# Next item's up projection ahead of the down projection in a hybrid encoder trunk with mixture of experts

### What is the reference?

```
def mixer_block(x, ...):
    h = rms_norm(x, norm_g)
    xa, ba, ca, val_b, gate_b, uv_c, gate_logits = jnp.split(h @ w_in, SPLITS, axis=-1)
    y_a = (ba * depthwise_conv(ca * xa, conv_a)) @ w_a_out                     # 3 taps
    z = depthwise_conv(val_b * sigmoid(gate_b), conv_b)                        # 31 taps
    y_b = silu(layer_norm(z, ln_b_g, ln_b_b)) @ w_b_out
    u, v = jnp.split(gelu(uv_c), 2, axis=-1)
    v = einsum(w_s, layer_norm(v, ln_c_g, ln_c_b)) + b_s                       # by chunks of 128
    y_c = (u * v) @ w_c_out
    g = sigmoid(gate_logits)
    return (g[0] * y_a + g[1] * y_b + g[2] * y_c) @ w_o

x = x + mixer_block(x, ...)
h = rms_norm(x)
# top group of 4, then the two best of its 8 experts, with weights w
x = x + sum over the two experts e of w * ((silu(h @ w1[e]) * (h @ w3[e])) @ w2[e])
out = rms_norm(x, norm_final)
```

### What was edited?

TensorE's program in the expert stage is turned: the up projection of item n+1 is issued before the down projection of item n, and the transposes of item n's activation stand in the middle of that up projection. ScalarE's order follows, and GpSimd fetches ahead of storing. Slots without a token keep an index out of bounds, so that the indirect DMA is to leave them out, both in gathering and in scattering; the half-full items' own path goes. In the mixer the second half of the additions to `z_sum` stands behind the splits of stage A1, the portions of taps are larger, and a split on GpSimd is made in four pieces.

```diff
-TAPS_IN_B, TAPS_IN_C, TAPS_IN_A = 13, 142, 1
+LO_PIECES = 4
+TAPS_IN_B, TAPS_IN_C, TAPS_IN_A = 13, 150, 2
...
-        ys = nc.dram_tensor("ys", [2 * T + RUN * SLOTS, D], F32, kind="Internal").ap()
+        ys = nc.dram_tensor("ys", [2 * T, D], F32, kind="Internal").ap()
...
+            def act_T(s, n):
+                pe.wait_ge(S["eact_ready"], n + 1)
+                for c in range(2):
+                    last = nc.tensor.transpose(st[s][:, c * P:(c + 1) * P], eact[s][:, c * P:(c + 1) * P], ident)
+                last.then_inc(S["eactT_ps"], 1)
+
-            def up(s, w):
+            def up(s, w, before):
                 for k in range(K):
                     for j in range(2):
                         last = nc.tensor.matmul(mm[s][0][j * SLOTS:(j + 1) * SLOTS, :], xgT[:, k, s * SLOTS:(s + 1) * SLOTS],
                                                 ew13[w][:, k, j, :], start=(k == 0), stop=(k == K - 1))
                     if k == K // 2 - 1:
                         last.then_inc(S["m13_half"], 1)
+                        if before is not None:
+                            act_T(1 - s, before)
                 last.then_inc(S["m13_done"], 1)
...
+            up_item(0, 0, None)
+            last_pair = pe.value_load(tab[0:1, T_N + 1:T_N + 2], min_val=PAIRS_MIN - 1, max_val=ITEMS // 2 - 1)
+            with pe.Fori(0, last_pair) as i:
+                up_item(2 * i + 1, 1, 2 * i)
+                pe.wait_ge(S["xg_ld"], i * 32 + 64)
+                rows_T()
+                down_item(2 * i, 0)
+                pe.wait_ge(S["xgT_ready"], i + 2)
+                up_item(2 * i + 2, 0, 2 * i + 1)
+                down_item(2 * i + 1, 1)
+            n = pe.snap(last_pair * 2)
+            up_item(n + 1, 1, n)
+            rows_in = pe.snap(last_pair * 32 + 64)
+            pe.wait_ge(S["xg_ld"], rows_in)
+            rows_T()
+            down_item(n, 0)
+            act_T(1, n + 1)
+            down_item(n + 1, 1)
...
             def split(p, s):
                 pool.wait_ge(S["w_hi_ready"], p + 1)
-                TTo(w_lo[s][:, :, :, :], w_raw[s][:, :, :, :], w_hi[s][:, :, :, :].bitcast(F32),
-                    ALU.subtract).then_inc(S["w_lo_ready"], 1)
+                for k in range(0, K, K // LO_PIECES):
+                    at_k = slice(k, k + K // LO_PIECES)
+                    last = TTo(w_lo[s][:, :, at_k, :], w_raw[s][:, :, at_k, :],
+                               w_hi[s][:, :, at_k, :].bitcast(F32), ALU.subtract)
+                last.then_inc(S["w_lo_ready"], 1)
...
             with pool.Fori(0, 4) as i:
                 for s in range(2):
                     split(2 * i + (PA1 + 2 + s), s)
-                pool.wait_ge(S["zb_conv"], i + 5)
-                pool.wait_ge(S["zsum_done"], i + 5)
-                TTo(z_sum[:, :], z_sum[:, :], zb[:, ds(i + 4, 1), :], ALU.add).then_inc(S["zsum_done"], 1)
+            for m in range(4, K):
+                pool.wait_ge(S["zb_conv"], m + 1)
+                pool.wait_ge(S["zsum_done"], m + 1)
+                TTo(z_sum[:, :], z_sum[:, :], zb[:, m, :], ALU.add).then_inc(S["zsum_done"], 1)
...
-            def fetch_rows(s, rows):
+            def fetch_rows(s):
                 nc.gpsimd.indirect_dma_start(
-                    xg[s * SLOTS:s * SLOTS + rows, :], None, hs[:, :],
-                    bass.IndirectOffsetOnAxis(ap=next_rows[s][0:rows, :], axis=0),
-                    bounds_check=T - 1).then_inc(S["xg_ld"], 16)
+                    xg[s * SLOTS:(s + 1) * SLOTS, :], None, hs[:, :],
+                    bass.IndirectOffsetOnAxis(ap=next_rows[s][:, :], axis=0),
+                    bounds_check=T - 1, oob_is_err=False).then_inc(S["xg_ld"], 16)
...
+                for j in range(2):
+                    nc.gpsimd.indirect_dma_start(
+                        ys_halves, bass.IndirectOffsetOnAxis(ap=item_rows[s][:, j:j + 1], axis=0),
+                        ey[s][j * SLOTS:(j + 1) * SLOTS, :], None,
+                        bounds_check=4 * T - 1, oob_is_err=False).then_inc(y_st[s], 16)
...
+            nc.gpsimd.memset(xg[:, :], 0.0).then_inc(S["xg_clear"], 1)
...
             with pool.Fori(0, pairs) as i:
+                fetch_pair(i + 2)
                 store(2 * i, 0)
-                fetch_pair(i + 2)
                 store(2 * i + 1, 1)
```

More of the change, by code:

```diff
@@ L179, in build @@
         row_x = small_tile("row_x", [P, RUN], U32)
-        reach = small_tile("reach", [P, E])
-        lessf = small_tile("lessf", [P, RUN])
-        less = small_tile("less", [P, RUN], I32)
         item_rows = [small_tile(f"item_rows{s}", [SLOTS, 2], U32) for s in range(2)]
@@ L233, in build @@
             rows_ready x_rows y_rows x_fetch y_store w_hi_half hp_hi_ready hp_lo_ready gate_scaled
-            value_scaled""".split()
+            value_scaled xg_clear""".split()
         S = {n: sem(n) for n in names}
@@ L487, in _ @@
             pe.wait_ge(S["tab_ready"], 1)
-            pairs = pe.value_load(tab[0:1, T_N:T_N + 1], min_val=PAIRS_MIN, max_val=ITEMS // 2)
             pe.sem_inc(S["m13_half"], 1)
@@ L528, in by_buffer, with up_item, down_item @@
                         products(s, 2)
+            def up_item(n, s, before):
+                turn = pe.value_load(tab[0:1, ds(n + T_TURN, 1)], min_val=16, max_val=16 * TURNS)
+                turn13 = pe.snap(turn * 2)
+                buf = pe.value_load(tab[0:1, ds(n + T_BUF, 1)], min_val=0, max_val=RING - 1)
+                by_buffer(buf, turn13, w13_ld, lambda s, w: up(s, w, before), s)
+            def down_item(n, s):
+                turn = pe.value_load(tab[0:1, ds(n + T_TURN, 1)], min_val=16, max_val=16 * TURNS)
+                buf = pe.value_load(tab[0:1, ds(n + T_BUF, 1)], min_val=0, max_val=RING - 1)
+                pe.wait_ge(S["eactT_ready"], n + 1)
+                by_buffer(buf, turn, w2_ld, down, s)
@@ L530, in _ @@
             pe.wait_ge(S["xg_ld"], 32)
             rows_T()
[L532 to L550, removed]
+            pe.wait_ge(S["xgT_ready"], 1)
@@ L715, in _, with up_sigmoid, copy_T, copy_y @@
             act.wait_ge(S["rows_stored"], 16 * TT)
-            pairs = act.value_load(tab[0:1, T_N:T_N + 1], min_val=PAIRS_MIN, max_val=ITEMS // 2)
-            def item(s, n, stored):
+            def up_sigmoid(n, s):
                 act.wait_ge(S["m13_done"], n + 2)
                 A(esig[s][:, :], mm[s][0][:, 0:FF // 2], ACT.Sigmoid).then_inc(S["esig_ready"], 1)
+            def copy_T(n, s):
                 act.wait_ge(S["eactT_ps"], n + 1)
                 A(eactT[s][:, :, :].rearrange("p a b -> p (a b)"), st[s][:, 0:2 * P], ACT.Copy).then_inc(S["eactT_ready"], 1)
+            def copy_y(n, s, stored):
                 if stored is not None:
@@ L727, in item @@
                 A(ey[s][:, :], mm[s][1][:, :], ACT.Copy).then_inc(S["y_copied"], 1)
-            for s in range(2):
-                item(s, s, None)
-            with act.Fori(1, pairs) as i:
-                for s in range(2):
-                    item(s, 2 * i + s, 32 * i)
+            up_sigmoid(0, 0)
+            for n in range(2):
+                copy_T(n, n)
+                up_sigmoid(n + 1, 1 - n)
+                copy_y(n, n, None)
+            last_pair = act.value_load(tab[0:1, T_N + 1:T_N + 2], min_val=PAIRS_MIN - 1, max_val=ITEMS // 2 - 1)
+            with act.Fori(1, last_pair) as i:
+                for s in range(2):
+                    copy_T(2 * i + s, s)
+                    up_sigmoid(2 * i + (s + 1), 1 - s)
+                    copy_y(2 * i + s, s, 32 * i)
+            n = act.snap(last_pair * 2)
+            stored = act.snap(last_pair * 32)
+            copy_T(n, 0)
+            up_sigmoid(n + 1, 1)
+            copy_y(n, 0, stored)
+            copy_T(n + 1, 1)
+            copy_y(n + 1, 1, stored)
             for t in range(TT):
@@ L825, in _ @@
                     split(2 * i + (PGC + 2 + s), s)
-            def half_empty(n):
-                return pool.value_load(less[0:1, ds(n, 1)], min_val=0, max_val=1) == 1
-            def fetch_rows(s, rows):
+            def fetch_rows(s):
                 nc.gpsimd.indirect_dma_start(
-                    xg[s * SLOTS:s * SLOTS + rows, :], None, hs[:, :],
-                    bass.IndirectOffsetOnAxis(ap=next_rows[s][0:rows, :], axis=0),
-                    bounds_check=T - 1).then_inc(S["xg_ld"], 16)
+                    xg[s * SLOTS:(s + 1) * SLOTS, :], None, hs[:, :],
+                    bass.IndirectOffsetOnAxis(ap=next_rows[s][:, :], axis=0),
+                    bounds_check=T - 1, oob_is_err=False).then_inc(S["xg_ld"], 16)
             def rows_of(n, s):
@@ L843, in fetch_pair @@
             def fetch_pair(i):
-                short = [half_empty(2 * i + s) for s in range(2)]
                 pool.wait_ge(S["xgT_ps"], i)
@@ L848, in fetch_pair @@
                     rows_of(2 * i + s, s)
[L849 to L859, removed]
+                    fetch_rows(s)
             def store(n, s):
-                short = half_empty(n)
```

(13 more changed lines are left out.)

### What did one profiled run look like?

One profiled execution on the slowest core, in us unless ns is written; L12 is line 12 of the kernel. 1 busy time (PEld: TensorE's weight loads), 2 busy tenths in 40 slices (PEclk: granted clock), 3 DMA queues, 4 the chain that ended last, 5 costly groups with the idle time before them and its releaser, 6 DMA issues.

```text
span 1250.0 us, 14433 instructions
## 1 busy us (share of the span) xinstructions
PE 1091.0 (87%) x4836; PEld 683.4 (55%) x4837; DVE 472.0 (38%) x701; ACT 286.6 (23%) x361; POOL 428.9 (34%) x293
## 2 busy tenths in 40 slices
PE   4899999994999999999999288889888888888870
PEld 2788888883878888888876123223333322333220
DVE  5898997345257426631112620010011001001104
ACT  5322333221345333432231201011010100100002
POOL 3244555443567234443441122222222222222220
PEclk9999999997999999999999689999999999999995
DMA  6122222220232133222256679999999999999975
GB/s 217 40 104 92 102 101 101 101 101 34 90 112 101 68 138 124 83 100 101 101 219 288 266 295 403 401 400 407 413 403 387 403 404 413 402 409 411 407 301 210
DMA packets 30951, 289.18 MB, mean 231 GB/s; under 512 B 4672, under 2 KB 4816, under 8 KB 11344
## 3 DMA queue, kind: packets, MB, share of 16 engines
q1 hardware_dynamic: 25056, 271.03, 55.0%
q0 software_dynamic: 5872, 17.85, 4.0%
HBM read 278.25 MB, written 10.62 MB: 231 GB/s over the span
## 4 chain that ended last, share of the span: by engine, by line
PE 82%; DVE 6%; DMA 5%; issue 3%; ACT 3%; SPq 0%; POOL 0%; POOLq 0%; DVEq 0%; ACTq 0%
PE mm L502 19%; PE mm L329 16%; PE mm L330 16%; PE mm L331 16%; PE mm L511 11%; DMA ew<-in_w 3%; PE st L547 1%; DVE eup L1289 1%; DVE eact L1291 1%; ACT esig L720 1%; ACT eactT L722 1%; DVE hp_lo L917 1%; PE st L434 1%; DVE x_tok L1300 1%; DMA w_raw<-in_stream 1%
## 5 line engine op out<-in xcount | busy, mean ns | idle before, releaser
L748 POOL TENSOR_TENSOR w_lo<-w_raw,w_hi 128x2048 fp32r<-128x2048 f32 x55 | 255.3, 4643 | 275.0 <-ACT w_hi L562 275.0
L502 PE MATMUL mm<-ew,xgT 128*64 128x512 f32 x1152 | 258.2, 601 | 5.4 <-DMA ew<-in_w 3.7
L329 PE MATMUL mm<-h_hi,w_hi 128*128 128x512 f32 x608 | 239.3, 394 | 19.8 <-issue 15.9
L330 PE MATMUL mm<-h_lo,w_hi 128*128 128x512 f32 x608 | 238.5, 392 | 0.0
L331 PE MATMUL mm<-h_hi,w_lo 128*128 128x512 f32 x608 | 238.2, 392 | 0.0
L1289 DVE TENSOR_TENSOR eup<-mm,esig 128x256 f32<-128x256 f32 x36 | 15.3, 425 | 438.1 <-ACT esig L720 438.1
L502 PEld LDWEIGHTS mm<-ew,xgT 128*64 128x64 f32 x1152 | 86.0, 139 | 171.5 <-issue 165.2
L511 PE MATMUL mm<-ew,eactT 128*64 128x512 f32 x576 | 148.2, 662 | 28.6 <-ACT eactT L722 28.6
L982 DVE SCALAR_TENSOR_TENSOR tr<-zb_pad,par,tr 128x512 f32<-128x512 f32 x232 | 155.8, 748 | 0.0
L329 PEld LDWEIGHTS mm<-h_hi,w_hi 128*128 128x128 f32 x608 | 115.2, 189 | 45.9 <-issue 21.5
L330 PEld LDWEIGHTS mm<-h_lo,w_hi 128*128 128x128 f32 x608 | 115.0, 189 | 24.5 <-issue 0.5
(11 more groups left out here) (253 smaller groups left out, 1130.2 us busy)
## 6 DMA issues: line engine op xcount, KB each, us to landing
ew<-in_w SPq DMA_DIRECT2D x96, 2048.0 KB, 22.2
w_raw<-in_stream SPq DMA_DIRECT2D x56, 1024.0 KB, 4.8
got<-ys SPq DMA_DIRECT2D x8, 512.0 KB, 7.3
xt<-in_xT SPq DMA_DIRECT2D x4, 512.0 KB, 8.9
x1T<-in_xT POOLq DMA_DIRECT2D x1, 2048.0 KB, 11.4
hs<-h SPq DMA_DIRECT2D x4, 512.0 KB, 5.8
out_dram<-x_tok SPq DMA_DIRECT2D x4, 512.0 KB, 2.6
ys<-ey,item_rows POOLq DMA_INDIRECT x72, 6.5
```

What stands on the lines that cost most here:

```text
L329: nc.tensor.matmul(acc[:, :], w_hi[s][:, j, k, :], hi[:, k, :], start=(k == 0), stop=False)
L330: nc.tensor.matmul(acc[:, :], w_hi[s][:, j, k, :], lo[:, k, :], start=False, stop=False)
L502: last = nc.tensor.matmul(mm[s][0][j * SLOTS:(j + 1) * SLOTS, :], xgT[:, k, s * SLOTS:(s + 1) * SLOTS], ew13[w][:, k, j, :], start=(k == 0 ...
L748: TTo(w_lo[s][:, :, :, :], w_raw[s][:, :, :, :], w_hi[s][:, :, :, :].bitcast(F32), ALU.subtract).then_inc(S["w_lo_ready"], 1)
```

### How long did it take before?

| | |
|---|---|
| time, median of 3 runs | 1254.95 us (1252.08 to 1255.45) |
| time of the profiled execution | 1251.85 us |
| its span | 1250.0 us |
| TensorE busy | 1091.0 us (87%) |
| VectorE, ScalarE, GpSimd busy | 38%, 23%, 34% |
| DMA | 289.18 MB, 231 GB/s over the span |
| an up projection at the full clock | 7.04 us |
| a down projection at the full clock | 3.65 us |
| first refill of the ring issued | at 726.81 us |
| w2 of the same expert issued | at 737.99 us |

### Faster or slower?

The kernel now needs 1.1% less time.

| | before | after |
|---|---|---|
| time, median of 4 runs | 1253.65 us (1252.08 to 1255.45) | 1239.78 us (1238.28 to 1242.9) |
| ratio | | 0.9892 [0.9867, 0.9918] |
| span of the profiled execution | 1250.0 us | 1238.3 us |

What follows compares the result with a forecast made beforehand. TensorE was taken to bound the time to the mixer's end, weight loads from the first expert on. 1254.95 - 17 (mixer) - 5 (experts) gave about 1233 us, range 1220 to 1243.

Steps and rivals of the forecast that it cites:

- The forecast of 17 us for this stall: Mixer, end of the pairs feeding branch A: nearly all of TensorE's 15.9 us standstill goes; mixer sum -17 us.
- the earlier end of the taps: Mixer: the convolution's taps end some 20 taps into the stage rather than after it, helping remove TensorE's standstill.
- the new order by itself: Expert stage: reordering alone brings next to nothing, only more waiting for weights, since DMA engines are full.
- At the first refill: Expert stage: an item's second-matrix buffer comes free only after the next up projection, costing about 4.5 us of idle queue.
- Behind the last weights: End of the expert stage: two down projections remain instead of one, costing about 4 us.
- the price of the rows: Expert stage, 745 to 1215 us: rows out of bounds move nothing, 4.7 MB less, saving about 13 us.
- The forecast's slower outcome: Out-of-bounds rows still cost descriptors, order costs 15 us at every start and end, mixer stall moves on; 1262 us, chance 0.03.

### Why was the prediction right in its direction and missed a third of its size?

The main cause of the faster kernel is one wait in the mixer. GpSimd used to wait 26.0 us for a convolved channel with the next stage's weight splits queued behind, and TensorE stood still for 15.9 us. With the additions put behind the splits and nothing else changed, the kernel took 1236.45 us against 1255.97 us, a ratio of 0.9856 [0.9835, 0.9877]; with all of the mixer's part (larger portions of taps and splits in four pieces besides) 0.9845 [0.9818, 0.9871]. The forecast of 17 us for this stall stands: the runs gave about 19 us, and the trace after has 137 matmuls in the slice that had 57. That the forecast named the earlier end of the taps as a part of the remedy did not bear out: with the additions moved and the taps ending as late as before (303.1 us against 302.3 us), the stall was gone.

The forecast said that the new order by itself, the next up projection ahead of the down projection, brings next to nothing, since the weight loads set the end. That was right in its reason: TensorE lost its 60 us of waits for the activation and its transposes and got 62.2 us of waits for weights. It was right, too, that the order costs something at either end. At the first refill 4.5 us were forecast and 4.1 us of idle queue measured. Behind the last weights 4 us were forecast and 6.5 us measured: 3.65 us are the second down projection, and 2.7 us came with the clock, since the first half of the last up projection ran for 6.36 us at a granted clock of 0.50 (the level of 1.2 GHz) after TensorE had been idle for 4.01 us. With the new order and all rows moved the kernel was 10.3 us slower than with the mixer's part alone, so the order cost about 10 us, where its two delays were forecast at 8.5 us.

The step that failed is the price of the rows: 4.7 MB less were to bring about 13 us. The megabytes came nearly as forecast (12.39 to 8.05 MB from 745 to 1215 us), but measured against the same order with all rows moved, leaving them out brought about 5 us, give or take 4 (ratios to the kernel before of 0.9892 [0.9867, 0.9918] and 0.9934 [0.9914, 0.9955]; from the first refill to the last up projection 480.5 us against 485.7 us). The price was taken from the mean of 16 DMA engines, and a load of weights lands when the slowest of them is done. The durations of all packets show where the time went, from the first refill to the end of the last weight packet, in us for the mean of 16 engines:

| | stretch | weight packets | row packets | idle |
|---|---|---|---|---|
| before | 483.5 | 450.2 | 34.5 | none |
| new order, all rows moved | 490.4 | 452.5 | 34.5 | 3.4 |
| the change | 485.2 | 450.4 | 24.3 | 10.5 |
| the change, slots dealt out evenly | 474.6 | 446.9 | 24.3 | 3.4 |

The change took 10.2 us of row packets out of the mean engine, and 7.1 us of that came back as idle engines (10.5 against 3.4 us). That leaves 3 us of the 13. The parts add up: 19.4 us from the mixer and 10.2 us of rows, less 7.1 us of uneven engines, 4.1 us at the first refill and 6.5 us behind the last weights, are 11.9 us, and the spans differ by 11.7 us.

The packets also show how a transfer of 64 slots is shared: in pairs of partitions round the 16 engines. The kernel before moved 32 or 64 slots of an item, the same number on every engine; counted over the 36 items, 98 rows each. The change moves the tokens alone, which fill the first slots: 97 rows on the busiest engine, 36 on the idlest, 64 in the mean. The trace after shows it at the end of the weights, where the DMA share falls from 0.96 to 0.14 over 12 us; before, it fell from 0.93 to 0.30 in 2 us and was then zero.

With the slots dealt out so that the busiest engine has 67 rows, and nothing else changed, the kernel took 1229.07 us, a ratio of 0.9784 [0.9767, 0.9801] to the kernel before, against 0.9892 [0.9867, 0.9918] for the change as it is. The last up projection started 470.2 us after the first refill, 10.3 us earlier than with the change. An estimate from the count comes near: a row there and back is 8 KB (a packet of 4096 B takes 159 ns), and 30 rows of 0.32 us less on the busiest engine are 9.6 us. So most of the saving that was forecast was there, on the wrong engines. Slots dealt out by blocks of four, with 108 rows on the busiest engine, took 1240.34 us, from the same number of packets of every size as the even dealing out: the pieces that empty slots leave are not the cause.

The forecast's slower outcome, about 1262 us, came with no sum that gives it, and none of its parts came: the pieces of a pair of empty slots take 9 ns, the order cost about 10 us once, and the mixer's stall did not move on.

The Trainium skill, "DMA: Bandwidth & Descriptors", section "Why a DMA increments its semaphore by 16 and not by 1", says that a transfer runs on up to 16 engines that finish independently, and that only the full count of 16 means that all data has landed. By that rule the busiest engine sets the landing, and these traces agree: 10.3 us between two dealings out of the same bytes.

The Trainium skill, "DMA: Bandwidth & Descriptors", section "Queues, rings and completion order", says that an engine takes turns between the queues it has work for, packet by packet. The chains agree: in the kernel after, the row packets on a busy engine lie some 0.6 to 0.8 us apart, with one weight packet of 612 ns between them, so a row delays the weights of its own engine.

Two things stay open. First, the row count of the busiest engine is only a rough measure: by it the rows left out should have saved 0.3 us (97 rows against 98) and not 3 to 5 us; and the dealing out by blocks of four, with 11 rows more on the busiest engine (3.5 us by the count), took only 1.2 us longer from the first refill to the last up projection than the change. Second, with the rows left out in the old order the kernel took 7.4 us less than with the mixer's part alone, but from the first refill to the last up projection it took 477.2 us against 479.1 us in the kernel before, which is 1.9 us. In the traced run of the mixer's part this stretch was 4.9 us longer than in the kernel before, with the same instructions: the same number of weight packets took 454.4 us of the mean engine instead of 450.2 us. What slowed them was not found, and it means that a difference of this size in one trace need not come from an edit.

### What carries over to other kernels?

Where transfers set the end, price a byte on the busiest DMA engine, not on the mean of all: leaving rows out helps only if what is left is spread over the engines. The mean DMA share shows it where a stream of loads ends, by a slope instead of an edge. And look for the wait that stands ahead of queued work in one engine's program: moving four additions behind the splits alone gave a ratio of 0.9856, and reordering the expert stage cost about 10 us. The even dealing out was not run with the old order; by these runs that would be the next thing to try.

### What did the runs show of the hardware that was not expected?

An indirect transfer of 64 partitions, 2 KB each when scattered, put the pairs of partitions 2e, 2e+1 and 32+2e, 33+2e on one engine, by its chains of packets and two other dealings out of the slots, and packed a pair into one packet of 4096 B. A row with its index out of bounds was not dropped: it left a piece of 4 B, so that a pair became 2052 B (85 ns) or 8 B (9 ns) instead of 4096 B (159 ns).
